# Stick-breaking scores over all 128 partitions, and one run of memory steps per unit, in a fused decoder layer

### What does this kernel compute?

```python
z = jnp.einsum('bhqd,bhkd->bhqk', q_blk, k_blk).astype(jnp.float32) * scale
log_beta = jax.nn.log_sigmoid(z)
log_1m = jnp.where(strict, jax.nn.log_sigmoid(-z), 0.0)
rev = lax.cumsum(log_1m, axis=3, reverse=True)
A = jnp.where(strict, jnp.exp(log_beta + rev - log_1m), 0.0)
outs.append(jnp.einsum('bhqk,bhkd->bhqd', A, v_blk))
...
kv = mem_n @ w_mkv          # (256 x 1024) @ (1024 x 2048), the "memory steps"
```

### What does the change do?

The queries get a second pair of tiles for the odd head. GpSimd fills them after `qsT` is out of its bank and group `go1` is full, and writes zeros over the other head's rows in both pairs: a copy and a clear of 64 x 512 in each of the two odd tiles, and a clear in each of the two even ones. The scores then take all 128 partitions of the keys, with zeros for the other head. In the loop over the units, all memory steps of a unit stand behind its scores, then the transposes, then all four value products.

```diff
+        qsThi_odd = at("qsThi_odd", 192, [P, 4, P], F32R)
+        qsTlo_odd = at("qsTlo_odd", 197, [P, 4, P], F32R)
...
+            pool.wait_ge(qs_hi, 1)
+            wait_evacuated(pool, "qsT")
+            wait_full(pool, "go1")
+            for both, odd in ((qsThi, qsThi_odd), (qsTlo, qsTlo_odd)):
+                copied = st.mark(pool.tensor_copy(odd[SBD:P], both[SBD:P]))
+                pool.memset(odd[0:SBD].bitcast(F32), 0.0).then_inc(qs_apart, 1)
+                st.settle(copied)
+                pool.memset(both[SBD:P].bitcast(F32), 0.0).then_inc(qs_apart, 1)
...
                 if u == 0:
-                    wait_evacuated(pe, "qsT")
+                    pe.wait_ge(qs_apart, 4)
                 wait_bank(pe, f"z{u}")
-                rows, c = slice(64 * r, 64 * r + 64), slice(hf * HALF, (hf + 1) * HALF)
-                ins = three(bank(f"z{u}"), qsThi[rows, pr, :], qsTlo[rows, pr, :], kshi[rows, pr, c], kslo[rows, pr, c], True, hf == 1)
+                c = slice(hf * HALF, (hf + 1) * HALF)
+                q_hi, q_lo = (qsThi_odd, qsTlo_odd) if r else (qsThi, qsTlo)
+                ins = three(bank(f"z{u}"), q_hi[:, pr, :], q_lo[:, pr, :], kshi[:, pr, c], kslo[:, pr, c], True, hf == 1)
...
-            def values(u, tiles):
+            def values(u):
                 h, hf = u // 2, u % 2
-                for j in tiles:
+                for j in range(4):
...
             for u in range(UNITS + 5):
-                steps = range(done[u - 1] if u else 6, done[u])
-                middle = steps[len(steps) // 2]
                 if u < UNITS:
                     scores(u)
-                memory_steps(steps[0], middle)
+                memory_steps(done[u - 1] if u else 6, done[u])
                 if 3 <= u < UNITS + 3:
                     turned(u - 3)
                 if 5 <= u:
-                    values(u - 5, range(0, 2))
-                memory_steps(middle, done[u])
-                if 5 <= u:
-                    values(u - 5, range(2, 4))
+                    values(u - 5)
```

More of the change, by code:

```diff
@@ L310, in build @@
         kt_hi, xt_hi, xt_lo, y_hi, y_lo = (sem(n) for n in ("kt_hi", "xt_hi", "xt_lo", "y_hi", "y_lo"))
-        qs_hi, ks_hi, ks_lo = (sem(n) for n in ("qs_hi", "ks_hi", "ks_lo"))
+        qs_hi, qs_apart, ks_hi, ks_lo = (sem(n) for n in ("qs_hi", "qs_apart", "ks_hi", "ks_lo"))
         gx_ready, ge_ready, gm_ready, gr_ready = (sem(n) for n in ("gx_ready", "ge_ready", "gm_ready", "gr_ready"))
```

### Where does the old version spend its time?

How to read it: one execution, slowest core, us unless ns; L and a number is a source line. 1 busy time by engine, 2 the same in 40 slices (tenths; PEclk the granted TensorE clock), 3 DMA queues, 4 the chain that set the end, 5 groups by cost and what they waited for, 6 DMA issues and landing times.

```text
span 423.9 us, 5570 instructions; the slowest of 8 cores (417.7 to 423.9 us)
## 1 busy us (share of the span) xinstructions
PE 410.6 (97%) x2042; PEld 333.4 (79%) x2042; DVE 280.2 (66%) x336; ACT 252.4 (60%) x385; POOL 2.1 (1%) x13
## 2 busy tenths in 40 slices
PE   7999699999999999999999999998999999999996
PEld 6777578888898897777678788876888888888884
DVE  2544695904422255526999982669767999998885
ACT  4567898435411115024765678795768798777772
POOL 2000000000000000000000000000000000000000
PEclk9999899999999999999999999999999999999999
DMA  7999991040433331048510331999669999999991
GB/s 197 305 337 345 337 308 67 0 148 2 150 99 101 101 72 78 0 148 237 200 60 2 101 100 45 280 326 350 240 199 273 308 343 345 317 334 344 331 329 53
DMA packets 23689, 83.84 MB, mean 198 GB/s; under 512 B 2768, under 2 KB 3056, under 8 KB 23536
## 3 DMA queue, kind: packets, MB, share of 16 engines
q1 hardware_dynamic: 23664, 83.49, 60.3%
HBM read 82.96 MB, written 0.52 MB: 197 GB/s over the span
## 4 chain that ended last, share of the span: by engine, by line
PE 76%; DMA 12%; DVE 4%; SPq 3%; ACT 3%; issue 2%; DVEq 0%; ACTq 0%
PE ps_all L469 23%; PE ps_all L471 21%; PE ps_all L470 21%; DMA xn<-x_n 8%; DMA raw<-weights 5%; PE ps_all L504 4%; PE ps_all L708 3%; DVE wlo L1183 2%; SPq L411 2%; ACT whi L864 1%; PE ps_all L647 1%; PE ps_all L556 1%; PE ps_all L566 1%; PE ps_all L797 1%; SPq L415 1%
## 5 line engine op out<-in xcount | busy, mean ns | idle before, releaser
L1183 DVE TENSOR_TENSOR wlo<-raw,whi 128x1024 fp32r<-128x1024 f32 x128 | 151.7, 1220 | 28.4 <-ACT whi L864 27.4
L864 ACT ACTIVATE whi<-raw 128x1024 fp32r<-128x1024 f32 x118 | 120.3, 1056 | 17.7 <-DMA raw<-weights 17.4
L469 PE MATMUL ps_all<-whi,hTb_hi 128*128 128x512 f32 x104 | 41.0, 394 | 0.9 <-ACT whi L864 0.8
L471 PE MATMUL ps_all<-wlo,hTb_hi 128*128 128x512 f32 x104 | 40.6, 390 | 0.0
L470 PE MATMUL ps_all<-whi,hTb_lo 128*128 128x512 f32 x104 | 40.5, 390 | 0.0
L469 PE MATMUL ps_all<-whi,xhi 128*128 128x512 f32 (+1 forms) x96 | 37.0, 386 | 0.0
L470 PE MATMUL ps_all<-whi,xlo 128*128 128x512 f32 (+1 forms) x96 | 36.5, 381 | 0.0
L471 PE MATMUL ps_all<-wlo,xhi 128*128 128x512 f32 (+1 forms) x96 | 36.5, 381 | 0.0
L469 PE MATMUL ps_all<-whi,mhi 128*128 128x512 f32 x64 | 28.7, 448 | 0.0
L469 PE MATMUL ps_all<-xhi,whi 128*128 128x512 f32 x64 | 26.0, 406 | 0.0
L471 PE MATMUL ps_all<-wlo,mhi 128*128 128x512 f32 x64 | 25.2, 393 | 0.0
(11 more groups left out here) (215 smaller groups left out, 802.2 us busy)
## 6 DMA issues: line engine op xcount, KB each, us to landing
raw<-weights SPq DMA_DIRECT2D x128, 512.0 KB, 14.5
xn<-x_n SPq DMA_DIRECT2D x15, 512.0 KB, 10.8
xraw<-x_t SPq DMA_DIRECT2D x7, 512.0 KB, 11.2
kgraw<-w_kg SPq DMA_DIRECT2D x4, 272.0 KB, 10.7
xn<-mem_n SPq DMA_DIRECT2D x2, 512.0 KB, 16.5
mraw<-mem_t SPq DMA_DIRECT2D x1, 1024.0 KB, 6.0
xraw<-x_t SPq DMA_DIRECT2D x2, 256.0 KB, 4.3
xres<-x_n SPq DMA_DIRECT2D x1, 512.0 KB, 5.9
```

Source lines behind the costliest of these rows:

```text
L469: pe.matmul(dst, s_hi, m_hi, start=first, stop=False, skip_group_check=True)
L471: return pe.matmul(dst, s_hi, m_lo, start=False, stop=last, skip_group_check=True)
L864: act.activation(w_hi_of(p)[:], raw[RAW_SLOT[p][0]][:], ACT.Identity).then_inc(hi_made["act"], 1)
L1183: dve.tensor_tensor(w_lo_of(p)[:], raw[RAW_SLOT[p][0]][:], w_hi_of(p)[:].bitcast(F32), ALU.subtract).then_inc(lo_made["dve"], 1)
```

### How long did it take before?

| what | value |
|---|---|
| time, median of 2 runs | 425.41 us (424.48 to 426.34) |
| the profiled execution: its time, and the span of its slowest core | 425.6 us, 423.9 us |
| TensorE, VectorE, ScalarE, GpSimd busy | 97%, 66%, 60%, 1% of the span |
| chain that ended last, by engine | TensorE 76%, DMA 12%, VectorE 4%, ScalarE 3% |
| scores of the 16 units | start at 199.1 us, the last one's at 246.4 us |
| DMA rate in 266 to 298 us, 298 to 320 us, 320 to 350 us | 299 to 337, 201, 325 GB/s |
| mean granted TensorE clock of the 8 cores | 0.988 to 1.000 |

### What was expected?

The prediction took TensorE's own instruction stream to bound the sixteen units: 4.2 us from full-height scores plus 1.3 us from grouped memory steps, together 5.5 us saved, giving 420.0 us, range 417.0 to 423.5.

### Did it help?

The edit hardly moved the run time (-0.43%).

| | before | after |
|---|---|---|
| time, median | 425.59 us (34 runs) | 423.50 us (35 runs) |
| ratio of the times, 95% interval | | 0.9957 (0.9945 to 0.9969) |
| profiled execution: time, span of its slowest core | 425.6 us, 423.9 us | 423.05 us, 421.3 us |
| first score to the transposes of `os`, the eight cores | 67.6 us on all | 66.3 to 66.5 us on six, 65.4 us on two |
| from those transposes to the end of the span | 156.6 to 157.7 us | 156.5 to 158.4 us |

The kernel became faster by 0.43%, about 1.8 us (1.3 to 2.3), a third of the 5.5 us forecast. All ratios in this document leave out the executions in which cores of one die, or of both, were granted a lower clock and the time was over 1.5% longer (in the last experiment three of six), and the medians do not, which is why the two medians here differ by 2.1 us.

What follows compares the result with a forecast made beforehand.

Steps and rivals of the forecast that it cites:

- TensorE never idles, so its own instruction stream sets the pace: Through the sixteen units TensorE has no idle time; its stream loses time only at borders between kinds of product.
- the forecast's own prices: Per unit on TensorE: 0.37 us for the 64-row form, less about 0.10 us per mask border, 0.08 us per value-product change.
- The forecast's rival: Later transposes delay VectorE, busy 6.90 of 7.00 us; TensorE waits, ending about 426 us; no chance of its own given.
- The cost of the 64-row form, 4.2 us after deductions: Scores in sixteen units: full rows save 5.9 us, less remaining costs after value products and at mask products, leaving 4.2 us.
- six starts without the change of form at 1.41 us: Around a score, six TensorE starts at 0.23 to 0.24 us would take 1.41 us instead of 1.78 us.
- eleven scores behind value products: In eleven units the score follows value products, and that change still costs about 0.08 us each.
- The grouping, 1.3 us gained: Memory steps put together remove one return from value to memory products in sixteen units, 0.08 us each, 1.3 us.
- GpSimd's copies off the path: Copies start at about 183 us and the first score stands at 199 us, so they cost nothing.
- the rest of the kernel shifts with the stretch: After the last value product, transfers from mq0 on and the DMA-heavy rest shift with it, keeping the saving nearly whole.

Runs made afterwards that it cites:

- the last experiment: Kernel before with only the scores over 128 rows, plus VectorE's splits of the third and fourth pairs of keys moved earlier; ratio 0.9892 (0.9870 to 0.9913).

### Why was the prediction wrong?

The forecast was 420.0 us, 5.5 us saved; measured were 423.50 us against 425.59 us, a ratio of 0.9957, about 1.8 us. All ratios below are of a kernel's time to that of the kernel before, and the stretch spoken of runs from the first score to the transposes of `os` on TensorE.

**The main cause: TensorE ran into two deadlines of VectorE.** The scores of units 8 and 12 are the first to use the third and the fourth pair of heads' keys, whose high and low parts (`kshi`, `kslo`) VectorE makes in the midst of its other work. Before the change the third pair of keys was ready 0.58 to 0.60 us ahead of score 8, and the fourth 1.13 to 1.15 us ahead of score 12. Without a wait TensorE comes to score 8 2.8 us sooner after the change (21.1 us behind the first score instead of 23.9 us). It stood still there for 1.9 us on all eight cores, and on six of them then worked at the lower clock level for most of 3.6 us (granted 0.53 on core 1). With both key splits moved ahead of less urgent splits in VectorE's queue, and no other edit, the ratio was 0.9909 instead of 0.9957, and the stretch 62.9 us instead of 65.4 to 66.5 us. With the third pair alone moved, the wait stood at score 12 instead, 2.4 us long, and the ratio was 0.9984. The same move of the third pair in the kernel before gave 1.0018.

The account of the stretch, from its 67.6 us before: the change without waits takes 62.9 us. Waiting for keys adds 2.5 us. On cores 5 and 7 this is the hole at score 8, 2.1 us by starts (2.9 us from the start of the value block, a unit's eight value passes, to the score, instead of 0.81), and a second one at score 12, 0.5 us by starts (score at 233.21 us, value block at 231.87 us on core 5). Together 2.6 us, and the stretch of these two cores, 65.4 us, is 2.5 us longer than without waits. Where the lower clock came it adds another 0.9 to 1.1 us net: from score 8 to score 9 core 1 took 4.45 us instead of 2.84, and then it had no wait at score 12. So of 4.7 us, about 3.6 were lost on six cores and 2.5 on two.

**"TensorE never idles, so its own instruction stream sets the pace": the step that failed.** It was true of the kernel before, and says nothing on how far ahead the others are. VectorE at 6.90 of 7.00 us was seen and used only for the rival. What was not asked is which of its products has the nearest deadline, although the code of the scores (`scores`) names it in its own waits. By the forecast's own prices TensorE was to reach score 8 about 2.4 us sooner (eight units at 0.37 us, less 0.4 us for four mask products and 0.2 us for two changes from value products), four times the margin of 0.6 us that the trace of the kernel before holds.

**The forecast's rival** had VectorE fall behind because the transposes come later in a unit. VectorE was the engine, but this was not the way: with only the full-height scores, and memory steps and transposes where they had been, the wait was 1.9 us all the same (ratio 0.9943), and with only the grouping there was none (ratio 1.0020).

**The cost of the 64-row form, 4.2 us after deductions:** right in kind and 0.8 us too low. With only the full-height scores, and the key splits moved so that nothing waited, the stretch fell by 5.0 us, from 67.6 to 62.6 us (ratio 0.9892). The forecast set six starts without the change of form at 1.41 us; they take 1.36 us, and 0.05 us in sixteen units is the 0.8 us. It also counted eleven scores behind value products where the loop has ten (units 6 to 15), which is 0.1 us. The Trainium skill, "TensorEngine Tiling (Array Packing)", section Key Properties, says that changing the tiling mode drains TensorE; the trace agrees in that the changes cost time: the six starts from the memory product ahead of a score to the end of the memory step behind it took 1.78 us across two such changes and 1.36 us without them.

**The grouping, 1.3 us gained: wrong in sign.** By itself it lengthened the stretch by 0.2 us, and by 0.2 to 0.3 us beside the full-height scores. The forecast counted the border that disappears and not what the longer value block costs (eight passes 0.94 us to the score, two halves 0.85 us), nor that in units with one step the memory products now stand behind the bf16 mask product; such a unit takes 3.08 us instead of 3.03. With the two terms as measured the forecast's sum is 5.0 - 0.25 = 4.75 us, and the stretch without waits is indeed 4.7 us shorter.

**GpSimd's copies off the path, and the rest of the kernel shifts with the stretch:** both right. The copies ran from 181.5 to 185.0 us on core 1, ahead of the first score at 196.4 us. From the transposes of `os` to the end of the span the cores took 156.5 to 158.4 us after the change and 156.6 to 157.7 us before. With the waits gone the stretch was 4.7 us shorter and the time about 3.9 us (2.9 to 4.8).

### What carries over to other kernels?

When one engine is never idle, list what it takes from the others and by how much each was early before speeding it up: margins of 0.6 and 1.1 us were invisible in every busy share, and they decided the result. If it becomes a wait, look at the order in the other engine's queue before its load; here VectorE stayed at 6.90 of 7.00 us and the waits went when two urgent splits were put ahead of less urgent ones. After one wait is removed, look for the next: with the first deadline alone mended, the time showed no gain against the kernel before.

### What did the runs show of the hardware that was not expected?

In the changed kernel TensorE lost its clock after a wait of 1.9 us on some cores and not on others of the same execution. With the same hole ahead of score 8, core 1 was granted 0.53 from 220.4 to 224.0 us, and core 5 was granted 1.00 from 218 to 226 us. The clock fell on six of eight cores in the changed kernel, on four with only the full-height scores, and on four with a hole of 2.4 us (the third pair of keys split earlier). In the five kernels without such a hole (the kernel before, the grouping alone, the earlier third pair in the kernel before, and the two with both pairs earlier) all cores were granted 1.00 from 200 to 262 us, which supports that the wait caused the fall.

The moment differs too. On core 1 the clock fell about 0.9 us after the work had resumed; on core 2 of the same execution it fell in the hole, ahead of the score at 220.22 us. The windows of core 2, and then the one of core 5:

```profile
219.50:220.00 0.50, 0.00 (x0) 0.00 (x0) 0.50 (x1) 0.09 (x1) 0.00 (x0) 0.90 0.00 0
220.00:220.50 0.50, 0.28 (x1) 0.31 (x2) 0.50 (x2) 0.00 (x0) 0.00 (x0) 0.50 0.00 0
```

```profile
218.00:226.00 8.00, 6.11 (x40) 5.09 (x39) 7.86 (x10) 3.86 (x8) 0.00 (x0) 1.00 0.00 0
```

The Trainium skill, "TensorE: Matmul & The Clock Gate", section What's actually happening, names the levels 1.2 and 2.4 GHz and says that activity releases the throttle; the trace agrees as to the levels, with granted shares of 0.50 and 1.00. What decides between cores with the same wait stays open.
